# Six row pieces of the modulation loaded and summed early, and a pooling step with its squares added by VectorE and its bias in the band product

### What does this kernel compute?

```python
for i in range(2):                      # layer 0: attention, layer 1: pooling
    sh1, sc1, g1, sh2, sc2, g2 = split(silu(c) @ ada_w[i] + ada_b[i], 6)
    hx = rmsnorm(x, norm_w[i, 0]) * (1 + sc1) + sh1
    hc = the same of the context, with silu(c_ctx)
    if i == 0:
        q, k, v = hx @ wqkv (keys and values of hc too); rmsnorm and 2-D rotary on q, k
        dx = softmax(q k / 8) v @ wo    # 16 heads, 4 key heads, 1280 keys
    else:
        pooled = centred window means of hx (windows 2, 4, 8, 16) - hx
        dx = (pooled @ pool_w (by group) + pool_b) * pool_scale
    x = x + g1 * dx
    h2 = rmsnorm(x, norm_w[i, 1]) * (1 + sc2) + sh2
    a = dwconv(h2 @ w_up) (width 3); val, gate = a
    x = x + g2 * ((silu(gate) * val) @ w_down)      # hidden 2816
return rmsnorm(x, final_norm)
```

### Which lines change?

1. Six row pieces (`PF`) are issued in the early DMA stretch, into four buffers `fr` that share memory with the column units `eu[2]` and `eu[3]`; each waits for the units that used it, or for the sum of the piece four before. VectorE sums four of them in its loop over the early units and two behind `x_low(1)`. All later pieces keep their places and counts in attention and the output projection (28 and 6); 20 are left for the feed-forward tiles, which `pieces_f` spreads over the same 20 tiles.
2. The token blocks 2, 3 and the context block, `tab` and `own` are issued between and behind these pieces; the query weights `wq[2]` and `wq[3]` also wait for the six sums.
3. ScalarE, VectorE and TensorE take their work around keys and queries in another order.
4. In the pooling VectorE adds the eight squares to one, of which TensorE takes the token sums; ScalarE takes the gains of the odd rows; the bias is a row of the band product instead of a ScalarE pass over x.

```diff
+        PF, PF_RING = 6, 4
+        fr = [at(f"fr{i}", [P, D], (100.75 + 4 * i) * KB) for i in range(PF_RING)]
...
         def pieces_s(s):
-            return range(PIECES_S * min(s, S_STEPS), PIECES_S * min(s + 1, S_STEPS))
+            return range(PF + PIECES_S * min(s, S_STEPS), PF + PIECES_S * min(s + 1, S_STEPS))
         def pieces_f(i):
-            r = PIECES_S * S_STEPS + PIECES_W
+            r = PF + PIECES_S * S_STEPS + PIECES_W
             left = NR - FT - r
             return range(r + left * i // (NI - 2), r + left * (i + 1) // (NI - 2)) if i < NI - 2 else range(0)
...
-            for b in (1, OB, 2, 3, CB):
+            def first_piece(r):
+                if r < PF_RING:
+                    sp.wait_ge(eu_rows, 3 + r // 2)
+                else:
+                    sp.wait_ge(ada_dve, r - PF_RING + 1)
+                sp.dma_start(fr[r % PF_RING][:, :], adr_d[r]).then_inc(ada_in[r % NJ], 16)
+
+            for b in (1, OB):
                 tokens(b)
+            for r in range(PF_RING):
+                first_piece(r)
+            tokens(2)
             sp.dma_start(tab[:, :, :], tab_d[:, :, :]).then_inc(tab_in, 16)
+            for r in range(PF_RING, PF):
+                first_piece(r)
+            for b in (3, CB):
+                tokens(b)
             sp.dma_start(own[:, :], own_d[:, :]).then_inc(own_in, 16)
             for g in range(4):
+                if g == 2:
+                    sp.wait_ge(ada_dve, PF)
                 sp.wait_ge(eu_rows, g + 1 + (NEU if g < NU - NEU else 0))
                 sp.dma_start(wq[g][:, :, :], wq_d[g]).then_inc(eu_in[g], 16)
...
-            for r in range(NJ):
+            for r in range(PF, PF + NJ):
                 piece(r)
...
             # norm_act(act, k), in the loop over m
+                if k and m % 2:
+                    act.activation(xa[:, m, 0:w], x[:, m, a:b], ACT.Copy, scale=nA[:, GAIN[k], m:m + 1]).then_inc(xa_act, 1)
                 act.activation(nsq[:, m, 0:w], x[:, m, a:b], ACT.Square).then_inc(nsq_ready, 1)
...
             # pool_act
-            act.wait_ge(mod_ready, 1)
-            act.wait_ge(py_ps, NWIN + 1)
-            for m in range(FT):
-                xs = x[:, m, HALO_L - 1:HALO_L - 1 + NP_OUT]
-                act.activation(xs, xs, ACT.Identity, bias=gb[:, m:m + 1]).then_inc(xg_ready, 1)
...
             # ScalarE, around the queries
             own_rstd()
-            x_squares(2)
...
-            own_modulated(0, FT // 2)
             k_squares(0)
-            own_modulated(FT // 2, FT)
             k_squares(1)
             k_rstd(0)
-            x_rstd(2)
+            own_modulated(0, FT)
+            x_squares(2)
             k_squares(2)
             k_squares(3)
             k_rstd(1)
             x_high(2)
             copied(0)
+            x_rstd(2)
             rstd_of(0)
             x_squares(3)
             copied(1)
             rstd_of(1)
             copied(2)
+            x_rstd(3)
             q_high(0)
             rstd_of(2)
-            x_rstd(3)
+            copied(3)
             x_squares(CB)
-            copied(3)
...
             # VectorE, loop over the early units, then the keys
+                if NH_E - 1 <= i < NU - 1:
+                    piece(i - NH_E + 1)
...
             x_low(1)
+            for r in range(PF_RING, PF):
+                piece(r)
             taken(0)
             taken(1)
             own_scale()
-            taken(2)
             tables_gained()
             k_rope(0)
+            taken(2)
...
             # VectorE, pooling
-                            dve.tensor_copy(y_shift[:, :], ps[:, SHIFT_BANK, AU:2 * AU]).then_inc(shift_kept, 1)
+                            dve.wait_ge(pool_in, 48)
+                            dve.tensor_tensor(y_shift[:, :], ps[:, SHIFT_BANK, AU:2 * AU], y_bias[:, :], ALU.add).then_inc(shift_kept, 1)
...
             gained_shift(1)
+            dve.wait_ge(nsq_ready, 2 * FT)
+            for n_k in (4, 2):
+                v = nsq[:, 0:n_k, 0:P + PT]
+                link(dve.tensor_tensor(v, v, nsq[:, n_k:2 * n_k, 0:P + PT], ALU.add))
+            dve.tensor_tensor(nsq[:, 0, 0:P + PT], nsq[:, 0, 0:P + PT], nsq[:, 1, 0:P + PT], ALU.add).then_inc(psq_ready, 1)
...
                 dve.wait_ge(pl_ps, m + 1)
-                dve.wait_ge(xg_ready, m + 1)
                 dve.scalar_tensor_tensor(x[:, m, p0:p0 + NP_OUT], pool_ps(m), gs[:, m:m + 1], x[:, m, p0:p0 + NP_OUT],
                                          ALU.mult, ALU.add).then_inc(x_ready, 1)
-                gained(1, m)
+                if m % 2 == 0:
+                    gained(1, m)
...
             # TensorE, keys and queries
             x_sums(1)
-            kv_tile(2)
-            x_sums(OB)
+            woven(2, [(2, [(x_sums, OB)])])
             kv_tile(3)
             project(0)
             x_sums(2)
...
-            woven(4, [(2, [(head_sums, 3)]), (4, [(x_sums, CB), (key_turned, 0)]), (6, [(key_turned, 1)])])
-            woven(5, [(4, [(key_turned, 2)]), (6, [(key_turned, 3)])])
+            woven(4, [(2, [(key_turned, 0)]), (6, [(head_sums, 3)])])
+            woven(5, [(2, [(x_sums, CB)]), (4, [(key_turned, 1)]), (6, [(key_turned, 2)]), (8, [(key_turned, 3)])])
...
             # TensorE, pooling
-            def token_sums(ms):
-                for m in ms:
-                    pe.wait_ge(nsq_ready, FT + m + 1)
-                    pe.matmul(ps[:, TS_BANK, 0:1], nsq[:, m, 0:P], ones[:, 0:1], start=m == 0, stop=m == FT - 1, skip_group_check=True)
-                    for g in range(NWIN):
-                        mm = pe.matmul(ps[32 * g:32 * (g + 1), TS_BANK, 1:2], nsq[:, m, PB - PA:PB - PA + 32], ones[:, 0:1], start=False, stop=m == FT - 1, skip_group_check=True)
-                if ms[-1] == FT - 1:
-                    mm.then_inc(pss_ready, 1)
-
-            token_product(0)
-            token_sums(range(0, 4))
-            token_product(1)
-            token_sums(range(4, 8))
-            token_product(2)
+            def token_sums():
+                pe.wait_ge(psq_ready, 1)
+                pe.matmul(ps[:, TS_BANK, 0:1], nsq[:, 0, 0:P], ones[:, 0:1], start=True, stop=True, skip_group_check=True)
+                for g in range(NWIN):
+                    mm = pe.matmul(ps[32 * g:32 * (g + 1), TS_BANK, 1:2], nsq[:, 0, PB - PA:PB - PA + 32], ones[:, 0:1], start=False, stop=True, skip_group_check=True)
+                mm.then_inc(pss_ready, 1)
+
+            for g in range(3):
+                token_product(g)
+            token_sums()
             token_product(3)
             tail_product()
...
             # host, band matrices
-            band[32 * g, c:c + NP_OUT] = main.sum(0)
+            band[32 * g, c:c + NP_OUT] = 1
+            band[32 * g + 1, c:c + NP_OUT] = main.sum(0)
```

More of the change, by code:

```diff
@@ L44 @@
 C_AB = 6 * FT + 2
-C_PB = C_AB + 2 * NMOD * FT
-C_PS = C_PB + FT
+C_PS = C_AB + 2 * NMOD * FT
 C_CV = C_PS + FT
@@ L69, with trunk @@
 NTAB = 2 * LT + 2
-def trunk(nc, xk, xw, cst_d, own_d, band_d, ade_d, adr_d, wkv_d, wq_d, wo_d, tab_d, ffn_d, pool_d, fn_d, out_d):
+def trunk(nc, xk, xw, cst_d, own_d, band_d, pbias_d, ade_d, adr_d, wkv_d, wq_d, wo_d, tab_d, ffn_d, pool_d, fn_d, out_d):
     fp32, fp32r = mybir.dt.float32, mybir.dt.float32r
@@ L142, in trunk @@
         xa = at("xa", [P, FT, NW + 1], 57.375 * KB)
+        y_bias = at("y_bias", [P, AU], 43.375 * KB)
         rbm = at("rbm", [P, NW], 42.75 * KB)
@@ L188, in trunk @@
         gs = small("gs", [P, FT])
-        gb = small("gb", [P, FT])
         ss = small("ss", [P, 2])
@@ L245, in trunk @@
         wo_ps = sem("wo_ps"); x_ready = sem("x_ready")
-        nsq_ready = sem("nsq_ready"); nss_ready = sem("nss_ready"); nln = sem("nln"); nrb_ready = sem("nrb_ready"); nx_ready = sem("nx_ready"); nxp_ready = sem("nxp_ready"); xg_ready = sem("xg_ready")
+        nsq_ready = sem("nsq_ready"); nss_ready = sem("nss_ready"); nln = sem("nln"); nrb_ready = sem("nrb_ready"); nx_ready = sem("nx_ready"); nxp_ready = sem("nxp_ready"); psq_ready = sem("psq_ready")
         na_dve = sem("na_dve"); na_act = sem("na_act"); hm_dve = sem("hm_dve"); hm_pool = sem("hm_pool"); modB_ready = sem("modB_ready")
         up_ps = sem("up_ps"); xa_ready = sem("xa_ready"); up_fixed = sem("up_fixed"); cu_ready = sem("cu_ready"); conv_done = sem("conv_done"); silu_ready = sem("silu_ready"); g_ready = sem("g_ready")
-        dn_done = sem("dn_done"); dn_fin = sem("dn_fin"); mod_ready = sem("mod_ready")
+        dn_done = sem("dn_done"); dn_fin = sem("dn_fin"); xa_act = sem("xa_act")
         modP_ready = sem("modP_ready"); pooln_ready = sem("pooln_ready"); bw_ps = sem("bw_ps"); shift_kept = sem("shift_kept"); pss_ready = sem("pss_ready"); prs_ready = sem("prs_ready"); py_ps = sem("py_ps"); py_dve = sem("py_dve"); py_act = sem("py_act"); pl_ps = sem("pl_ps"); o_gained = sem("o_gained"); o_scaled = [sem(f"o_scaled{n}") for n in range(2)]
@@ L261, in pieces_s @@
         def pieces_s(s):
```

(43 more changed lines are left out.)

### What did one profiled run look like?

The page is one execution under the profiler, slowest core; times in us unless marked ns, Lnnn a source line. Parts: engine busy times, 40 slices in busy tenths (PEclk is TensorE's granted clock), DMA queues, the critical chain, the costliest instruction groups (busy, mean ns, idle before and its releaser), DMA issues.

```text
span 552.1 us, 9060 instructions; the slowest of 8 cores (544.5 to 552.1 us)
## 1 busy us (share of the span) xinstructions
PE 499.8 (91%) x3558; PEld 414.4 (75%) x3558; DVE 332.2 (60%) x722; ACT 206.5 (37%) x474; POOL 41.4 (7%) x35
## 2 busy tenths in 40 slices
PE   2589979789988899989999999978999999999994
PEld 2356669567455555547989999978997899998993
DVE  0312398888686702874776546544542778986665
ACT  2425374662221435322142222111153653344544
POOL 0403333600000000000000000000000100020000
PEclk9589998899979999989999999999997999999998
DMA  8999900000743999999999999999999499999601
GB/s 239 335 341 316 337 8 0 1 0 2 229 144 126 308 333 336 341 327 327 340 332 338 341 330 337 339 338 342 341 326 340 157 321 331 342 350 327 242 1 39
DMA packets 21354, 140.84 MB, mean 255 GB/s; under 512 B 2368, under 2 KB 2496, under 8 KB 12224
## 3 DMA queue, kind: packets, MB, share of 16 engines
q1 hardware_dynamic: 21312, 140.27, 75.5%
HBM read 139.73 MB, written 0.52 MB: 254 GB/s over the span
## 4 chain that ended last, share of the span: by engine, by line
PE 56%; DMA 11%; DVE 7%; ACT 2%; issue 1%; SPq 0%; DVEq 0%; ACTq 0%
PE ps L1553 27%; DMA ada<-adr_dram 8%; PE ps L1562 7%; PE ps L1576 5%; PE ps L1484 3%; DMA slot<-ffn_dram 3%; DVE ada L797 2%; PE ps L1207 2%; PE ps L1328 2%; PE ps L1339 1%; PE ps L1622 1%; PE ps L1446 1%; DVE h L1061 1%; DVE mx L935 1%; PE ps L1478 1%
## 5 line engine op out<-in xcount | busy, mean ns | idle before, releaser
L1553 PE MATMUL ps<-h,slot 128*128 128x147 f32 (+1 forms) x1344 | 167.4, 281 | 5.9 <-DMA slot<-ffn_dram 4.6
L1553 PEld LDWEIGHTS ps<-h,slot 128*128 128x128 f32 x1344 | 164.1, 190 | 8.9 <-DMA slot<-ffn_dram 5.2
L797 DVE SCALAR_TENSOR_TENSOR ada<-ada,crow 128x1024 f32<-128x1024 f32 x60 | 72.2, 1221 | 30.8 <-DMA ada<-adr_dram 30.6
L733 ACT ACTIVATE cu<-ps,cst 128x145 f32<-128x145 f32 (+1 forms) x88 | 39.7, 462 | 99.9 <-PE ps L1553 97.9
L1084 DVE SCALAR_TENSOR_TENSOR cv<-ps,cst,cu 128x145 f32<-128x145 f32 (+1 forms) x88 | 31.5, 358 | 59.2 <-ACT cu L733 59.2
L1562 PE MATMUL ps<-gt,slot 128*128 128x145 f32 x352 | 47.3, 288 | 1.0 <-DVE gt L1103 0.8
L1562 PEld LDWEIGHTS ps<-gt,slot 128*128 128x128 f32 x352 | 44.8, 190 | 1.8 <-DVE gt L1103 1.4
L935 DVE TENSOR_REDUCE mx<-ps 128x1 f32<-128x512 f32 (+3 forms) x60 | 32.1, 591 | 11.5 <-PE ps L1328 11.5
L707 ACT ACTIVATE pr<-ps 128x588 f32<-128x588 f32 x40 | 24.4, 658 | 36.2 <-PE ps L1435 36.2
L739 ACT ACTIVATE sg<-cv 128x145 f32<-128x145 f32 (+1 forms) x44 | 14.0, 318 | 56.6 <-DVE cv L1085 56.6
L1085 DVE SCALAR_TENSOR_TENSOR cv<-ps,cst,cv 128x145 f32<-128x145 f32 (+1 forms) x88 | 31.7, 361 | 3.1
(11 more groups left out here) (212 smaller groups left out, 741.0 us busy)
## 6 DMA issues: line engine op xcount, KB each, us to landing
slot<-ffn_dram SPq DMA_DIRECT2D x44, 1536.0 KB, 19.7
ada<-adr_dram SPq DMA_DIRECT2D x60, 512.0 KB, 14.1
eu<-ade_dram SPq DMA_DIRECT2D x8, 1024.0 KB, 21.1
lu<-ade_dram SPq DMA_DIRECT2D x6, 1024.0 KB, 6.4
xb<-xk_dram SPq DMA_DIRECT2D x5, 1024.0 KB, 23.4
wq<-wq_dram SPq DMA_DIRECT2D x4, 1024.0 KB, 14.5
wo<-wo_dram SPq DMA_DIRECT2D x2, 2048.0 KB, 22.5
lp<-adr_dram SPq DMA_DIRECT2D x8, 512.0 KB, 8.4
```

Source lines behind the costliest of these rows:

```text
L733: act.activation(cu[g % 2][z][:, 0:w - 2], ps[:, 2 * (g % 2) + z, 1:w - 1], ACT.Identity, bias=cst[:, cw(l, 3, z) + i:cw(l, 3, z) + i + 1] ...
L797: dve.scalar_tensor_tensor(w[:, :], w[:, :], 1.0, crow[:, :], ALU.mult, ALU.mult, accum_out=macc[:, f:f + 1]).then_inc(ada_dve, 1)
L1553: mm = pe.matmul(ps[:, 2 * (g % 2) + z, 0:w], slot[g % NS][:, c:c + P], h[:, k, a:b], start=k == 0, stop=k == FT - 1)
```

### How long did it take before?

| what | value |
|---|---|
| time, median of 3 runs | 553.89 us (553.11 to 554.38) |
| profiled execution, its own time | 553.92 us |
| its span on the slowest core (core 5) | 552.1 us |
| spans of the 8 cores | 544.5 to 552.1 us |
| TensorE busy | 499.8 us (91%) |
| VectorE busy | 332.2 us (60%) |
| ScalarE busy | 206.5 us (37%) |
| DMA, 0 to 50 us | busy 0.95, 307 GB/s |
| DMA, 50 to 70 us | busy 0.92, 318 GB/s |
| DMA, 70 to 137 us | busy 0.00 |
| DMA, 186 to 412 us | busy 0.99 to 1.00, 331 to 337 GB/s |
| TensorE busy, 70 to 90 us | 15.99 us of 20, granted clock 0.83 |
| VectorE busy, 70 to 90 us | 19.14 us of 20 |
| a piece's sum on VectorE (L797) | mean 1.221 us, x60 |
| TensorE at L1299, waits for ScalarE (L589), 50 to 137 us | 6.9 us, 2 times |

### Did it help?

The edit saved 0.95% of the run time.

The changed kernel takes 548.41 us (median of 4, 548.21 to 550.01) beside 554.13 us for the kernel before (553.11 to 554.82): a ratio of 0.9905, 95% interval 0.988 to 0.9929. A second measurement of the same pair gave 548.74 against 553.96 us, 0.9909 (0.9893 to 0.9926). So it is faster by 5.7 us, within the predicted range and 1.4 us short of the predicted 547.0 us.

What follows compares the result with a forecast made beforehand. It took TensorE to be held by slot waits on DMA in layer 0 and by forty narrow sums in the pooling. 2 + 4.5 + 0.5 = 7 us, so 547.0 us, 8 times in 10 between 542.5 and 551.5.

Steps and rivals of the forecast that it cites:

- The pooling: Pooling after layer 0: with three adds on VectorE and five sums left, the tail product ends near 420.4 us, gaining 4.5 us.
- Half of the gains handed to ScalarE: Updates of x after the pooling: handing half of the gains to ScalarE takes about 0.5 us more off.
- three waits of 4.6 us at slots 15 to 17: Layer 0's feed-forward part: these waits go and one of about 2.5 us comes at slot 14, 2 us gained of 4.6.
- the 2 us of gain: Layer 0's feed-forward part: what is gained of 4.6 us of slot waits once a new wait of about 2.5 us comes.
- I count 0: Early stretch: 3 MB more go ahead of wq, landing at about 71 us; VectorE has room until 66 us; no change.
- its way to a slower time: Dense stretch, 70 to 137 us: late wq, tokens and sums push it back 9 us, ending at 556 us; slower 0.07.

### Why was the prediction right, and which of its steps were not?

**The main cause.** The kernel became 5.7 us faster because of the pooling, whose token sums left TensorE: with the pooling's changes alone it took 548.7 to 549.2 us, against 554.1 us before. Two more effects nearly cancelled. The new order around the queries gave 5.6 us: with it as well, and no early pieces, the kernel took 543.2 to 543.5 us. The six row pieces of the modulation matrix that are loaded and summed early took 5 us back: with them added, which is the changed kernel, 548.4 us. The forecast of 547.0 us held, but partly by luck, as this gain and this loss, which it had both put at nothing, were of nearly one size.

**The pooling: 4.5 us were forecast up to the first update of x.** The cause was right, and the size in the median of the cores. The stretch from layer 0's last product to that update fell from 11.4 us (9.7 to 12.8 by core) to 7.1 us on every core, 4.3 us in the median and 5.7 us on the slowest cores of the two profiles. With nothing but the token sums put back on TensorE it was 11.3 to 12.8 us again, and the kernel took 553.1 us. The prediction read the stretch on one core only and did not price the clock: there it was granted at 0.73, and on cores that kept 1.00 the old stretch was 9.7 us. So the change saves 2.6 us of work, and up to 3.1 us more of clock. The three adds took 1.57 us, forecast at about 1.3.

**Half of the gains handed to ScalarE: 0.5 us were forecast.** The stretch from the first update of x to layer 1's second tile went from 8.9 to 8.7 us. The term was 0.2 us.

**Layer 0: three waits of 4.6 us at slots 15 to 17 were to go, one of about 2.5 us at slot 14 to come.** A slot is the weights of one tile of the feed-forward part. The mechanism was right, the size was off. The queue issues two row pieces behind each slot, each piece waits for the sum of the one seven before, and VectorE now summed one per tile. Slot 14 was issued at 349.6 us on the slowest core (forecast 351 us). But its transfer took 10.2 us there, not 6, and the wait was 5.8 us. On the four cores that issued it at 343.8 to 346.7 us it landed in 7.0 to 7.4 us, and TensorE waited 2.6 to 3.0 us, near the forecast; on the four that issued it at 347.2 to 349.6 us it took 9.3 to 10.2 us and TensorE waited 4.9 to 5.8 us. The kernel's time is that of the slowest core. The wait also cost clock, which the prediction had not: on the slowest core the granted clock was 0.50 from 358 to 362 us and 0.73 from 362 to 366 us, where it had been 1.00 in the whole part on the slowest core before. So the 2 us of gain were nothing: the part took 137.1 us before and 137.6 us after, in the median. That the pace of the sums did it was shown by changing it alone: with the 20 pieces summed over 15 tiles instead of 20, slot 14 went out at 330 us, the part took 132.0 us, and the kernel 540.2 to 541.4 us. The early pieces had earned their 9 us of DMA time, and a wait for a sum kept the queue from using it. With that pace they do pay, as the kernel without them took 543.2 to 543.5 us.

**The early stretch, up to the first query product: "I count 0".** This step failed twice. It said that VectorE had room for the sums of the early pieces until 66 us. VectorE was idle then, but idle because it waited, and the sums stand ahead of the shifts that TensorE's last unit columns and bias rows need. These rows of VectorE on core 1 of the changed kernel show it:

```profile
47.59 2.30 DVE L812 SCALAR_TENSOR_TENSOR fr<-fr,crow 128x1024 f32<-128x1024 f32 x1 [2.88 <-DMA fr<-adr_dram]
...
49.82 0.15 DVE L852 TENSOR_TENSOR shp<-ps,cst 128x4 f32<-128x4 f32 x1
49.89 2.21 DVE L812 SCALAR_TENSOR_TENSOR fr<-fr,crow 128x1024 f32<-128x1024 f32 x1
...
53.77 1.21 DVE L812 SCALAR_TENSOR_TENSOR fr<-fr,crow 128x1024 f32<-128x1024 f32 x1
```

Each 0.15 us shift stands behind a sum of up to 2.3 us. TensorE's bias rows started at 55.3 us instead of 52.8 us and its clock sank to a mean of 0.50 from 54 to 60 us, where it had 0.78 before. The first query product came at 73.0 us instead of 68.9 us. With the first four sums cut to 8 columns it came at 71.1 us, beside 73.7 us in the changed kernel measured next to it; most of the loss was VectorE's, and part of the rest was DMA's, as TensorE then waited up to 4.1 us for the query weights. Those weights had been forecast to land at about 71 us. The kernel's time did not follow, though: its median was 549.0 us beside 548.7 us, and why the slowest core gained nothing stays open. The prediction had named late weights and the sums of the fifth and sixth piece as its way to a slower time, by 9 us; the push was 4.1 us, and most of it came from the first four sums.

The second failure: the new order was not priced at all. Before, TensorE waited 6.7 to 7.4 us in two places for ScalarE's squares of the queries (`ksq`). These waits stood in the profile before, and the diff moved work around them. With the new order they are gone, but other waits, of 3.6 and 3.0 us and three of about 1 us, came in their place. From the first query product to the first row of score maxima it took 101.0 us instead of 107.9 us. In the mean of the cores TensorE's idle time there fell by only 2.5 us, and its work at the half clock (1.2 of 2.4 GHz) from 15.8 to 8.8 us, which is an estimated 3.5 us: the larger part of the gain was clock. That the broken-up waits are what kept the clock up is argued from the traces and was not tested alone. The runs without early pieces price the order, clock included, at 5.6 us (549.0 to 543.3 us).

### What carries over to other kernels?

Idle time of an engine is no room by itself: ask what it waits for, and whether the work that you put there stands ahead of that. Where a queue issues in order and one of its transfers waits for a consumer, the consumer's pace sets the issue of everything behind it; when you take transfers out of such a queue, set the pace anew and don't spread what is left over the old number of steps. A change that reorders instructions has a price of its own: list the waits that stand in the reordered stretch and give each a term. Then give TensorE's clock behind the long waits a term too: where the same number of instructions takes less time after a change, the gain was not in the waits. And read such a term on more than one core, as the slowest core sets the time.

### What did the runs show of the hardware?

**A lower clock in a stretch without a gap.** In the old pooling the stretch was longer than 9.7 us on five of the eight cores; on core 5 the granted clock fell to a mean of 0.73, though TensorE was recorded as busy for all of the 12.79 us, in part with matmuls of one column. On core 3 the same 124 matmuls ran at 1.00 in 9.68 us. With 55 matmul records in place of 124 it stayed at 1.00 on all eight cores. What made it fall on some cores and not on others stays open.

**VectorE's sum beside GpSimd's add.** VectorE's sum of a row piece, 1,024 columns, took 1.22 us in its 54 later places in the changed kernel, and 2.30, 2.21 and 1.66 us for the first three early pieces on core 1 (at 47.59, 49.89 and 52.10 us). GpSimd's rows of the same core and time:

```profile
46.43 2.38 POOL L422 TENSOR_TENSOR xsq<-xsq 128x1024 f32<-128x1024 f32 x1 [22.16 <-ACT xsq L518]
48.88 2.13 POOL L424 TENSOR_TENSOR xsq<-xsq 128x512 f32<-128x512 f32 x1
51.09 1.58 POOL L426 TENSOR_TENSOR xs<-xsq 128x256 f32<-128x256 f32 x1
```

Each long sum began while an add was running and ended 1.1 us after it; the sum at 53.77 us, with no add beside it, took 1.21 us. The Trainium skill, SBUF — State Buffer, "SBUF: two separate sides", says that a VectorE instruction with two SBUF inputs and a GpSimd one take their shared port pair as an exclusive lock, so that the later one waits. This trace agrees.

**A late transfer beside a neighbour's.** The late slot cost 2.6 to 3.0 us of waiting on four cores and 4.9 to 5.8 us on the other four, and each of the pairs 0 and 1, 2 and 3, 4 and 5, 6 and 7 has one of either kind: the core that issued first waited less. The windows 346 to 350 and 350 to 354 us of core 0 (last column GB/s):

```profile
346.00:350.00 4.00, 4.00 (x34) 4.00 (x33) 1.48 (x4) 1.13 (x3) 0.00 (x0) 1.00 0.87 297
350.00:354.00 4.00, 1.36 (x8) 1.14 (x7) 1.46 (x3) 0.15 (x1) 0.00 (x0) 0.82 1.03 421
```

And of core 1, by its own clock of the span:

```profile
346.00:350.00 4.00, 4.00 (x34) 4.00 (x33) 2.19 (x5) 0.80 (x2) 0.00 (x0) 1.00 0.16 57
350.00:354.00 4.00, 4.00 (x33) 3.82 (x31) 1.70 (x5) 1.27 (x3) 0.00 (x0) 1.00 0.61 211
```

Core 0 had issued its slots 3.6 us earlier and drew 421 GB/s, above the 331 to 337 GB/s of a saturated stretch, while core 1, which had just begun (DMA share 0.61), moved 211 GB/s; in the next 4 us they had 326 and 295 GB/s. Core 1's slot took 10.2 us, core 0's 7.0 us. The Trainium skill, SBUF — State Buffer, "A bandwidth-pool intuition that's wrong (but worth ruling out)", gives 716 GB/s per memory stack for two cores, or about 358 GB/s for each. The 632 GB/s of this pair are in keeping with the first figure; the 421 GB/s of core 0 lie above the second, so the halves were not fixed here. That the two cores share one stack, and that their spans begin together, was not tested apart.
